# Two-layer hybrid-attention and expert encoder: three weight slots renamed around the router, and two small groups of TensorE matmuls moved there

### What is the reference?

```python
for l in range(DEPTH):
    mod = (cond @ w_ada[l] + b_ada[l])[:, None, :]
    sh1, sc1, g1, sh2, sc2, g2 = jnp.split(mod, N_MOD, axis=-1)
    h = rms_norm(x, norm1[l]) * (1.0 + sc1) + sh1
    x = x + g1 * hybrid_mixer(h, ...)          # attention; ends with @ w_o
    h = rms_norm(x, norm2[l]) * (1.0 + sc2) + sh2
    x = x + g2 * grouped_moe(h, ...)           # router, sort by expert,
                                               # (silu(xb @ w1[e]) * (xb @ w3[e])) @ w2[e]
return rms_norm(x, norm_f)
```

### What does the change do?

It does three things. (1) In `MOE_LOADS` the slots 4, 5 and 6 take each other's place everywhere: 4 becomes 5, 5 becomes 6, 6 becomes 4. (2) The first loads wait accordingly: `w3` of the first expert for the eighth product of the output projection instead of the seventh, `w3` of the second for the last partial logits instead of the eighth product, and `w3` of the third no longer for the partial logits, though still for the first gather. (3) On TensorE, the larger part of `next_mod` (first layer only) now runs ahead of pass 0's slot table instead of behind it, and the slot table of all passes runs ahead of the wait for the first gather instead of behind the transposes of its tokens.

```diff
-MOE_LOADS = ((0, 2, 0), (1, 0, 1), (1, 2, 2), (0, 0, 3), (0, 1, 4), (1, 1, 5),
-             (2, 0, 7), (2, 1, 6), (3, 0, 3), (3, 1, 4), (2, 2, 1), (4, 0, 7),
+MOE_LOADS = ((0, 2, 0), (1, 0, 1), (1, 2, 2), (0, 0, 3), (0, 1, 5), (1, 1, 6),
+             (2, 0, 7), (2, 1, 4), (3, 0, 3), (3, 1, 5), (2, 2, 1), (4, 0, 7),
...
-                wait(sp, wo_r, l * 8 + 7)
+                wait(sp, wo_r, l * 8 + 8)
                 load_w3(0, STATIC[0])
-                wait(sp, wo_r, l * 8 + 8)
+                wait(sp, lp4_r, l * NT + NT)
                 load_w3(1, STATIC[1])
 
                 wait(sp, ord_s, l + 1)
...
                 wait(sp, xn_st, l * 64 + 64)
                 load_w1(2, rank[2])
                 wait(sp, xg_s[0], l * (16 * gathers(0)) + 16)
-                wait(sp, lp4_r, l * NT + NT)
                 load_w3(2, rank[2])
...
                 pe.matmul(bank[3][:, 0:E], utri_b, ra_b[:, 0:E], start=True, stop=True).then_inc(rk_r, 1)
+                next_mod(5, 2 * NC)
 
                 def slot_table(n, slots, per_token, slots_done, done):
...
                 slot_table(1, first_slot, places_b, fs_s, ft_r)
-                next_mod(5, 2 * NC)
+                slot_table(PASSES, slot_of, chosen, ds_s, tp_r)
...
                 pe.wait_ge(xg_s[0], l * (16 * gathers(0)) + 16)
                 token_transposes(l * TR + TR_X0, 0, 0)
-                slot_table(PASSES, slot_of, chosen, ds_s, tp_r)
                 for p in range(PASSES):
```

### What did one profiled run look like?

The page is one execution under the profiler, slowest core; times in us unless marked ns, Lnnn a source line. Parts: engine busy times, 40 slices in busy tenths (PEclk is TensorE's granted clock), DMA queues, the critical chain, the costliest instruction groups (busy, mean ns, idle before and its releaser), DMA issues.

```text
span 1546.0 us, 19921 instructions
## 1 busy us (share of the span) xinstructions
PE 1461.4 (95%) x7688; PEld 797.8 (52%) x7689; DVE 615.0 (40%) x1395; ACT 427.2 (28%) x988; POOL 87.1 (6%) x96
## 2 busy tenths in 40 slices
PE   4998999999999799999899899999999969999997
PEld 1565555677754443343346555666776433333333
DVE  0377554565742511111165774464333251111115
ACT  1427565300011211111141565541000122111112
POOL 0000002000000101100000000110000010111000
PEclk8999999999999799999999999999999979999999
DMA  9626073225282799999972703401303368999994
GB/s 361 243 84 247 2 247 107 83 67 151 65 316 97 287 372 392 421 419 422 375 272 109 243 35 122 151 1 41 109 1 152 148 231 340 407 408 420 424 413 188
DMA packets 94874, 346.80 MB, mean 224 GB/s; under 512 B 13738, under 2 KB 37898, under 8 KB 80376
## 3 DMA queue, kind: packets, MB, share of 16 engines
q1 hardware_dynamic: 69152, 305.68, 50.8%
q0 software_dynamic: 8976, 31.40, 5.5%
q10 hardware_dynamic: 16648, 8.40, 1.9%
HBM read 331.55 MB, written 21.00 MB: 228 GB/s over the span
## 4 chain that ended last, share of the span: by engine, by line
PE 87%; DMA 6%; DVE 3%; ACT 2%; issue 1%; DVEq 0%; SPq 0%; POOLq 0%; ACTq 0%
PE bank L2130 18%; PE bank L1868 13%; PE bank L1811 10%; PE bank L2141 9%; PE bank L2036 7%; PE bank L1910 7%; PE bank L1925 5%; PE bank L1935 4%; PE bank L1945 4%; DMA ring<-in_w 3%; PE bank L1851 2%; PE bank L1775 2%; DMA ring<-in_w_ada 1%; PE bank L1740 1%; PE bank L2096 1%
## 5 line engine op out<-in xcount | busy, mean ns | idle before, releaser
L2130 PE MATMUL bank<-ring,reg_b 128*32 128x512 f32 (+2 forms) x1312 | 269.0, 602 | 2.1 <-ACT reg_b L1113 2.1
L1811 PE MATMUL bank<-ring,hT 128*128 128x512 f32 (+3 forms) x512 | 158.9, 471 | 2.4 <-ACT hT L946 2.4
L2130 PEld LDWEIGHTS bank<-ring,reg_b 128*32 128x32 f32 (+2 forms) x1312 | 86.4, 125 | 139.7 <-issue 136.9
L2141 PE MATMUL bank<-ring,reg_b 128*32 128x512 f32 (+2 forms) x768 | 141.5, 594 | 6.8 <-DMA ring<-in_w 5.4
L1811 PEld LDWEIGHTS bank<-ring,hT 128*128 128x128 f32 x512 | 97.7, 192 | 59.0 <-issue 32.2
L1910 PE MATMUL bank<-reg_a,ring 128*128 128x512 f32 x256 | 112.6, 593 | 0.9 <-issue 0.9
L2036 PE MATMUL bank<-ring,reg_b 128*128 128x512 f32 x256 | 113.0, 596 | 0.0
L1113 ACT ACTIVATE reg_b<-bank,cur 128x128 f32<-128x128 f32 x176 | 64.0, 470 | 164.9 <-PE bank L2096 164.9
L1025 ACT ACTIVATE reg_f<-bank,nmax 128x512 f32<-128x512 f32 x128 | 87.2, 684 | 57.2 <-DVE nmax L1337 56.1
L1337 DVE TENSOR_REDUCE nmax<-bank 128x1 f32<-128x512 f32 x128 | 83.7, 685 | 47.9 <-PE bank L1925 47.7
L2141 PEld LDWEIGHTS bank<-ring,reg_b 128*32 128x32 f32 (+2 forms) x768 | 47.6, 123 | 78.7 <-issue 76.1
(11 more groups left out here) (305 smaller groups left out, 1832.8 us busy)
## 6 DMA issues: line engine op xcount, KB each, us to landing
ring<-in_w SPq DMA_DIRECT2D x72, 2048.0 KB, 15.4
ring<-in_w_ada SPq DMA_DIRECT2D x19, 2048.0 KB, 11.8
reg_a<-in_w SPq DMA_DIRECT2D x12, 2048.0 KB, 12.7
hT<-in_w SPq DMA_DIRECT2D x12, 2048.0 KB, 15.6
ring<-in_w_in SPq DMA_DIRECT2D x10, 2048.0 KB, 19.3
vb<-in_w_ada ACTq DMA_DIRECT2D x16, 512.0 KB, 3.9
ring<-in_w_o SPq DMA_DIRECT2D x4, 2048.0 KB, 8.1
ring<-in_w_proj_a SPq DMA_DIRECT2D x8, 512.0 KB, 10.7
```

The lines of the kernel that those rows point to most:

```text
L1811: ins = pe.matmul(bank[z_bank(k)][:, 0:n], hT[:, c, t * P:(t + 1) * P], w[:, c, :], start=c == 0, stop=c == NC - 1)
L2130: ins = pe.matmul(bank[bk][at:at + n, :], xsT[:, p % 2, c, at:at + n], slot(MOE_SLOT[j, m], NC, F)[:, c, :], start=c == 0, stop=c == NC - 1)
L2141: ins = pe.matmul(bank[6 + h][at:at + n, :], uT[:, c, at:at + n], slot(MOE_SLOT[j, 2], 4, D)[:, c, h * 512:(h + 1) * 512], start=c == 0, s ...
```

### What were the times without the change?

| | |
|---|---|
| time, median of 3 (lowest, highest) | 1547.94 us (1547.73, 1548.61) |
| profiled execution: its time, its span | 1547.94 us, 1546.0 us |
| TensorE matmul busy | 1461.4 us (95%) |
| VectorE busy | 615.0 us (40%) |
| ScalarE busy | 427.2 us (28%) |
| DMA | 346.80 MB, mean 224 GB/s |
| idle of TensorE ahead of the `w2` products (L2141) that a weight load ended | 5.4 us in 4 waits, all in the last passes of the two layers |
| from the end of one layer's logits to the first expert products | 503.9 to 521.1 us in the first layer, 1253.2 to 1270.6 us in the second |

### What happened to the run time?

The kernel now needs 0.85% more time.

The changed kernel takes 1561.75 us (median of 4, 1559.01 to 1563.49) where the kernel before takes 1548.28 us (median of 4): 13.5 us more, ratio 1.0085 with a 95% interval of 1.0066 to 1.0102. The forecast was 1552.3 us. The profiled execution took 1558.41 us, and its span is 1556.4 us, 10.4 us over that of before.

What follows compares the result with a forecast made beforehand. Between logits and first expert products, one chain was taken to bound both layers: VectorE's routing, TensorE's small tables, first gather, token transposes. 3.6 + 1.4 less about 0.6 gave 4.4 us slower: 1552.3 us, range 1549.4 to 1554.6.

Steps and rivals of the forecast that it cites:

- The term that the forecast put at nothing: Two later `w3` loads, both layers: still some 20 us until their use, so nothing was counted for them.
- TensorE's order: Between logits and first expert products: moved reduction and table of all passes start transposes 3.6 and 1.4 us later.
- The first term: First layer: moved reduction delays pass 0's table and VectorE's last slots, so the token transposes begin 3.6 us later.
- The credit for an earlier clock: Token transposes, both layers: table matmuls right ahead may bring full clock earlier, up to 0.7 us a layer; about 0.6 taken off.
- the forecast's rival: Last passes: weight stream runs ahead, 5.4 us of waits absorb the delay, ending at 1548 us; chance 0.21 within 0.2%.

### Why was the prediction wrong?

**The main cause.** The change makes the first two 2 MB loads of `w3` weights leave later, and in the first layer the second of them then leaves 2.4 us ahead of the 0.5 MB store that writes the last normed tokens. The store lands after 9.8 us instead of 3.8. The first gather of tokens must wait for it, so it too leaves later, and now within about 1 us of a 2 MB `w1` load, beside which it takes up to 9.9 us instead of 4.4. TensorE has nothing to do until the gather has landed. With these two waits moved in the kernel before and nothing else, it took 1562.42 us against 1547.52 us; the whole change takes 1561.75 us against 1548.28. With the second load moved behind the gather, and so away from the store, the changed kernel took 1554.14 us.

**The step that failed.** The forecast counted nothing for the later `w3` loads, because their weights are not used for another 20 us. That is true, and no product waited for them. But it looked only at who waits for the load, and not at what else needs the DMA engines at the time it now occupies. The store stood in the trace of before at 506.07 us with 3.8 us to its landing, and GpSimd's wait for it had a slack of about 3 us: landed near 509.9, needed at 512.7, when the table was ready. A store of 9.8 us overdraws that. The term that the forecast put at nothing measured 14.9 us by itself, with only the waits of the two loads moved, and 13.9 us with the slots renamed as well.

**Why a short DMA got so slow.** The store, the gather and a 2 MB load are 144 packets each, 3.6 KB apiece for the short ones and 14.6 KB for the load. The store of the changed kernel, issued at 504.80 us, had none of its packets through by 508 us, and 131 of them passed from 510.5 us on, when the load was nearly done. With the two waits moved alone, the gather left 0.14 us ahead of the load: it had no packet through for 4.2 us, 51 beside 65 of the load in the next 3 us, and 93 behind them. In the changed kernel it left 0.84 us ahead, and from 518 to 523 us 88 of its packets passed beside 92 of the load. The Trainium skill says in "DMA: Bandwidth & Descriptors", section "Queues, rings and completion order", that each DMA engine goes round robin between the queues it has work for, a packet at a time. The trace agrees for that stretch of 5 us: 88 packets against 92, so the gather got 0.36 of 1.87 MB, a fifth of the bytes. It is not the whole account: why the store's first packets came only 4 us after its issue (1 to 2 us in the kernel before), and those of the gather that left 0.14 us ahead of the load only after 4.2 us (about 2 us before), is not shown, nor whether that rule's packet is the one that the profile counts.

**The second collision carries more than the first.** With both waits moved and the `w1` load held behind the gather, the store still took 9.9 and 8.9 us but the gather 4.1 and 4.2 us, and the kernel took 1551.76 us against 1547.96: 3.8 us for the late store alone. With the `w1` load in its old place the two waits cost 14.9 us, so the other 11 us come from the gather beside `w1`. The margin of before was small. Before, `w1` left 2.85 and 2.36 us behind the gather, which took 4.4 and 4.5 us; at 1.00 us the gather took 5.4 us, and at 0.86 us or less 8.3 to 9.9 us. Both wait for the store, and each for a result of VectorE as well: the gather for pass 0's table, ready some 3 us earlier, the `w1` load for the experts' order. With the reduction in its old place, and `w1` not held back, that load left 14.0 us behind the start of the last logits products in the first layer and 13.7 in the second, whether the store took 3.4 or 9.9 us. So a delay of the store moved the gather towards the load, and not the load.

**TensorE's order: right in mechanism, and small.** The forecast had the moved reduction delay the first slot table, in the first layer, and the table of all passes hold up the token transposes: 3.6 us in the first layer and 1.4 in the second. With only these two pieces moved the kernel took 1553.20 us against 1547.52, and the transposes came 2.9 and 1.4 us later. The first term was too large by 0.7 us: 0.2 us because the reduction starts 0.04 us after the ranks' last product starts and not at its end, 0.2 us because the table behind it, its slots long ready, took only 0.56 us, and 0.3 us because VectorE's steps from there to the last slot took 7.0 us instead of 7.3.

**The credit for an earlier clock did not come.** The forecast took off 0.6 us because small matmuls right ahead of the transposes might bring full clock sooner. In the second layer of the kernel with only TensorE's order changed, the transposes start at 1271.86 us, and the granted clock is 0.50 (1.2 GHz) from 1274.5 to 1276.5 us, 0.71 on average from 1276.5 to 1279, and 1.00 (2.4 GHz) behind that. Before, the transposes start at 1267.82 us, and it is 0.67 from 1270.5 to 1272.5 and 1.00 behind that. Ahead of the transposes TensorE had been idle for 7 us in both, but for 16 short matmuls in 1.36 us in the changed order. So full clock came some 2 us later against the transposes, and the expert products of pass 0 took 15.58 us instead of 14.51: 1.1 us more. That is one layer, and it does not show a rule: in the first layer full clock came 6.0 us behind the start of the transposes before and 6.2 us behind it with the order changed. Over both layers of all the kernels run, it came 3.5 to 6.3 us behind with TensorE's order of before, and 6.1 to 7.9 us behind with the changed one. So no run shows the credit, and how much of the delay is due to the order stays open.

**The two parts don't add up.** Loads alone cost 13.9 us and the order alone 5.7 us, but both together 13.5 us. They delay the same point: in the changed kernel the table of all passes is done at 520.1 us, while the gather lands at 525.7. The later one sets the time, and the order's cost hides under the gather's. The new slots have no visible part in it: with the slots of before and the two waits moved, the kernel took 1562.42 us, and with the new slots and TensorE's order of before 1561.45 us.

**Absorption in the last passes.** By the forecast's rival the delay would have been made up by TensorE's waits for weights in the last passes, and the time have stayed at 1548 us. It is not seen: in the profiled execution, the first layer's 8.7 us are 8.5 us at the last logits of the second layer. At the second layer's transposes the changed kernel is 9.5 us behind the kernel before, and its span ends 10.4 us behind: nothing was won back in the last passes, though TensorE's waits for weights there fell from 5.4 to 4.1 us.

### What carries over to other kernels?

Before a load is moved, list every DMA that runs in its new place and ask what waits for each; a load that nobody waits for soon can still slow one that somebody waits for now. Wherever a short store or gather took over 6 us here, most of the 2 MB load beside it was through before it landed, so keep big loads away from short stores and gathers on the critical chain, or hold the load until the short one has landed: with the two late `w3` loads in place, holding one `w1` load back took the kernel from 1562.42 to 1551.76 us.

### What was not expected of the hardware?

- In these runs a store of 0.5 MB landed in 3.1 to 3.8 us with the engines nearly free, and in 6.9 to 9.9 us with a 2 MB load issued 2 to 3 us ahead of it; a gather of 0.5 MB in 4.1 to 4.5 us, and in 8.3 to 9.9 us beside a load issued within 0.9 us of it, before or after.
- Two DMAs with equally many packets need not share the engines evenly. A store issued 2.4 us behind a load had its first packets through only 4 us after its issue, where it took 1 to 2 us without the load; a gather issued 0.14 us ahead of a load waited 4.2 us for its first packet, where it took about 2 us with the load 2.85 us behind.
- The outcome is steep. With only the second `w3` load moved behind the logits, one layer of one execution lost 7.3 us and the other nothing, by a store of 9.3 or 6.9 us, and the times of that kernel spread over 11.7 us (nine runs, 1547.53 to 1559.21) where 17 runs of the kernel before, beside it, spread over 5.4 us.
